# A hybrid decoder step on one core: cached rotary keys turned without a swap product, and five smaller moves

### Which function is being tuned?

```
krope = concat(past_krope, k_rope_new)                 # cached rotary keys are stored unrotated
k = rmsnorm(concat(latent @ w_uk, krope)) * g          # one root per position and head
k_rope = x * cos + swap(x) * sin                       # swap: (x1, x2) -> (-x2, x1)
scores = q . k ; softmax ; values from the latent
mk, mv = memory keys and values: rmsnorm(mem) @ w_xk, @ w_xv     # 256 memory tokens
```

### What does the change do?

- The cached keys are turned without a swap product. DVE makes two arrays at pair 5, keys times gain times cosine (`krC`) and keys times gain times sine (`krS`). `rotary` multiplies the first by the turned query and the second by its swapped partner, with the sign in the query. The sample's query stage makes that partner: two more DVE operations of 32 columns, one more small product on PE, four more masked copies (`qblk`), and `qbs` grows from 16 to 32 columns.
- The first two samples' key queries (`seq_in`) are written before the rotary ones.
- The memory keys' first unit is copied by ACT at pair 5 and split by DVE at pair 6; in the first layer ACT waits before it for the sums of squares, whose buffer it fills, and the root's power moves to pair 6.
- POOL reads a sample's page numbers before it waits for `lat_used`.
- Parts 18 and 20 move from pairs 1 and 3 of sample 3 to pairs 4 and 5.
- `query_sums` runs one unit later; those of the last two heads stand behind the first raw scores.
- `gvs_n` shares the memory of `krN`, and ACT waits for `gvs_out` before it writes `krN` for sample 0.

```diff
-          12: (2, 0), 14: (2, 2), 13: (2, 3), 15: (2, 6), 16: (2, 7), 17: (3, 0), 18: (3, 1), 19: (3, 2), 20: (3, 3), 21: (3, 6), 22: (3, 7),
+          12: (2, 0), 14: (2, 2), 13: (2, 3), 15: (2, 6), 16: (2, 7), 17: (3, 0), 19: (3, 2), 18: (3, 4), 20: (3, 5), 21: (3, 6), 22: (3, 7),
...
-        gvs_n = sb("gvs_n", [B, 256])
+        gvs_n = krN[0:B, 0:8, :].rearrange("p g c -> p (g c)")
...
# POOL
                 for b in range(1, B):
+                    at_page = page_numbers(mybir.EngineType.Pool, b * PAGES)
                     wait_ge(sems["lat_used"], at["lat_used"].free())
-                    load(page_numbers(mybir.EngineType.Pool, b * PAGES), b % 2, range(PAGES))
+                    load(at_page, b % 2, range(PAGES))
                     maximum()
...
# ACT, keys
-                        if mem and l == 0 and pair == 5:
+                        if mem and pair == 5:
+                            if l == 0:
+                                act.wait_ge(sems["ssum_ready"], 2)
+                            split_units(1, hi_mk)
+                        if mem and l == 0 and pair == 6:
                             power(P, NM + 2)
-                        if mem and pair == 6:
-                            split_units(1, hi_mk)
...
                         if pair == 3:
+                            if b == 0:
+                                act.wait_ge(gvs_out, 16 * (l + 1))
...
# DVE, the sample's queries
                         step(v.tensor_scalar(s_cos, s_norm, cos_s, None, ALU.mult))
+                        step(v.tensor_scalar(q_sin, s_norm[:, 0, :], sin_s, None, ALU.mult))
...
-                        freed(v.scalar_tensor_tensor(s_rot, tile()[0:QK, 0:64].rearrange("p (n c) -> p n c", n=2), sin_s, s_cos, ALU.mult, ALU.add))
+                        step(v.scalar_tensor_tensor(s_rot, t.rearrange("p (n c) -> p n c", n=2), sin_s, s_cos, ALU.mult, ALU.add))
+                        freed(v.scalar_tensor_tensor(q_swap, t[:, 0:32], cos_s, q_sin, ALU.mult, ALU.subtract))
...
                 freed(v.tensor_copy(qt[:, :, :, :], tile()[:, 0:64].rearrange("p (c h b) -> p c b h", c=2, h=H)))
+                key_queries(0)
+                key_queries(1)
                 t = tile()
+                q_turned, q_other = (t[:, c:c + 32].rearrange("p (h b) -> p b h", h=H) for c in (0, 32))
                 for j in range(4):
-                    ins = v.tensor_scalar(qblk[:, :, j, :], t[:, 0:32].rearrange("p (h b) -> p b h", h=H), hm[:, j:j + 1], None, ALU.mult)
+                    step(v.tensor_scalar(qblk[:, :, 0, j, :], q_turned, hm[:, j:j + 1], None, ALU.mult))
+                    ins = v.tensor_scalar(qblk[:, :, 1, j, :], q_other, hm[:, j:j + 1], -1.0, ALU.mult, ALU.mult)
...
-                prepare(0)
-                prepare(1)
+                rotary_queries(0)
+                rotary_queries(1)
...
# DVE, keys
                         elif n == 5:
+                            t = tile().rearrange("p (g n) -> p g n", g=4)
+                            cos4, sin4 = (con[:, c:c + 512].rearrange("p (g n) -> p g n", g=4) for c in (C_COS4, C_SIN4))
-                            freed(v.tensor_scalar(krC[:, :, :], tile().rearrange("p (g n) -> p g n", g=4), gain[:, G_KR4:G_KR4 + 1], None, ALU.mult))
-                            tell("kr_scaled")
+                            step(v.scalar_tensor_tensor(krC[:, :, :], t, gain[:, G_KR4:G_KR4 + 1], cos4, ALU.mult, ALU.mult))
+                            freed(v.scalar_tensor_tensor(krS[:, :, :], t, gain[:, G_KR4:G_KR4 + 1], sin4, ALU.mult, ALU.mult))
+                            tell("kr_rot")
                             if b:
                                 values(before)
...
                         elif n == 6:
-                            step(v.tensor_tensor(krS[:, :, :], krC[:, :, :], con[:, C_COS4:C_COS4 + 512].rearrange("p (g n) -> p g n", g=4), ALU.mult))
+                            if mem:
+                                split_unit(hi_mk)
                             wait("kr_sq")
-                            v.tensor_reduce(ssr[:, :], krQ[:, :, :], AXX, ALU.add)
-                            freed(v.tensor_tensor(krC[:, :, :], tile().rearrange("p (g n) -> p g n", g=4),
-                                                  con[:, C_SIN4:C_SIN4 + 512].rearrange("p (g n) -> p g n", g=4), ALU.mult))
-                            step(v.tensor_tensor(krS[:, :, :], krS[:, :, :], krC[:, :, :], ALU.add))
-                            tell("kr_rot")
-                        elif n == 7 and mem:
-                            if l == 0:
-                                newton(P, NM + 2, rBm[:, :])
-                            split_unit(hi_mk)
+                            step(v.tensor_reduce(ssr[:, :], krQ[:, :, :], AXX, ALU.add))
+                        elif n == 7 and mem and l == 0:
+                            newton(P, NM + 2, rBm[:, :])
...
# PE
-                ready(mm(bank()[:, 0:32], rep[0:QK, :], s_rot[:, 0, :], start=True, stop=True))
+                mm(t[:, 0:32], rep[0:QK, :], s_rot[:, 0, :], start=True, stop=True)
+                ready(mm(t[:, 32:64], rep[0:QK, :], q_swap, start=True, stop=True))
...
-                        ins = mm(t[:, 16 * g:16 * g + 16], krS[:, g, :], qbs[:, b % 2, :], start=True, stop=True)
+                        ins = product(t[:, 16 * g:16 * g + 16], [(krC[:, g, :], qbs[:, b % 2, 0:16]), (krS[:, g, :], qbs[:, b % 2, 16:32])])
...
-                        if n == 6:
-                            wait("kr_scaled")
-                            ready(product(bank(), [(swap4, krC[:, :, :])]))
...
-                    if i:
-                        query_sums(i - 1)
+                    if i > 1:
+                        query_sums(i - 2)
...
                 raw_scores((0,))
+                query_sums(H - 2)
                 query_sums(H - 1).then_inc(sems["xq_stat"], 1)
```

More of the change, by code:

```diff
@@ L92 @@
     gate_in=0, gate_la=0, gate_dec=0, qbd_ready=0, att_ready=0, gvs_ready=0, gst_ready=0, gla_state=0, gla_raw=0, mix_side=0,
-    kr_scaled=0, kr_rot=0, dec_max=0, dec_in=0, dec_sum=0, olat_ready=0, km_raw=0, km_stat=0, km_ready=0,
+    kr_rot=0, dec_max=0, dec_in=0, dec_sum=0, olat_ready=0, km_raw=0, km_stat=0, km_ready=0,
     xq_raw=0, xq_stat=0, xk_ready=0, xv_sum=0, head_out=0, x_in=0, x_p=0, x_t=0, hot_q=0, xs_in=0, hot_p=0, xs_out=0, xo_ready=0,
@@ L154, in decoder @@
         qt = sb("qt", [P, 2, B, H])
-        qblk = sb("qblk", [P, B, 4, H])
+        qblk = sb("qblk", [P, B, 2, 4, H])
         snew = sb("snew", [P, B, H])
@@ L169, in decoder @@
         qg = sb("qg", [NOPE, H, B])
-        qbs = sb("qbs", [P, 2, 16])
+        qbs = sb("qbs", [P, 2, 32])
         sprod = sb("sprod", [QK, H, B])
@@ L224, in decoder @@
         s_raw, s_sq, s_norm, s_cos, s_rot = (within(m, c, 2, H * B)[0:QK] for c in (720, 784, 848, 912, 976))
+        q_sin, q_swap = s_raw[:, 0, :], s_raw[:, 1, :]
         xS, xP = within(qkA_f, 0, 4, 2, NM), within(sq_f, 0, 4, 2, NM)
@@ L383, in _ @@
                                pstate_nat[bass.ds(l, 1), :, :, :].rearrange("a b j c -> (a b) j c")).then_inc(copied, 16)
+                at_page = page_numbers(mybir.EngineType.Pool, 0)
                 wait_ge(sems["lat_used"], at["lat_used"].free())
                 wait_ge(sems["z_ready"], 15 * l + 8)
-                load(page_numbers(mybir.EngineType.Pool, 0), 0, range(PAGES))
+                load(at_page, 0, range(PAGES))
                 wait_ge(sems["gvs_ready"], l + 1)
-                pool.dma_start(gvs, gvs_n[:, :]).then_inc(gvs_out, 16)
+                pool.dma_start(gvs, gvs_n).then_inc(gvs_out, 16)
                 wait_ge(sems["z_ready"], 15 * l + 15)
@@ L848, in _, with key_queries, rotary_queries @@
                 dve.wait_ge(con_in, 16)
-                def prepare(b):
+                def key_queries(b):
                     step(v.tensor_copy(wuq_b[:, b % 2, :, 256:260], qt[:, :, b, :]))
                     tell("seq_in")
-                    step(v.tensor_copy(qbs[:, b % 2, :], qblk[:, b, :, :].rearrange("p j h -> p (j h)")))
+                def rotary_queries(b):
+                    step(v.tensor_copy(qbs[:, b % 2, :], qblk[:, b, :, :, :].rearrange("p s j h -> p (s j h)")))
                     tell("rot_in")
@@ L912, in _ @@
                         tell("s_ready")
-                        freed(v.tensor_copy(gvs_n[:, :], tile()[0:B, 0:256]))
+                        freed(v.tensor_copy(gvs_n, tile()[0:B, 0:256]))
                         tell("gvs_ready")
                 freed(v.tensor_copy(qt[:, :, :, :], tile()[:, 0:64].rearrange("p (c h b) -> p c b h", c=2, h=H)))
+                key_queries(0)
+                key_queries(1)
                 t = tile()
+                q_turned, q_other = (t[:, c:c + 32].rearrange("p (h b) -> p b h", h=H) for c in (0, 32))
                 for j in range(4):
-                    ins = v.tensor_scalar(qblk[:, :, j, :], t[:, 0:32].rearrange("p (h b) -> p b h", h=H), hm[:, j:j + 1], None, ALU.mult)
```

(9 more changed lines are left out.)

1 line of the change is left out of this document (added).

### What did one profiled run look like?

One profiled execution on the slowest core, in us unless ns is written; L12 is line 12 of the kernel. 1 busy time (PEld: TensorE's weight loads), 2 busy tenths in 40 slices (PEclk: granted clock), 3 DMA queues, 4 the chain that ended last, 5 costly groups with the idle time before them and its releaser, 6 DMA issues.

```text
span 1305.4 us, 24181 instructions
## 1 busy us (share of the span) xinstructions
PE 1227.1 (94%) x9292; PEld 1093.5 (84%) x9292; DVE 819.2 (63%) x1392; ACT 510.7 (39%) x908; POOL 200.6 (15%) x343
## 2 busy tenths in 40 slices
PE   4999989988999999999999999899799899999998
PEld 4976766767988799999999677577699878999998
DVE  5576675757674776654555667657658658766432
ACT  4241322434343455643432223232433425565331
POOL 1242333220100000000012713224100000000000
PEclk8999989998999999999999899899899999999999
DMA  8724655571458745555474446456435795545542
GB/s 324 246 60 145 184 173 173 167 262 66 162 200 357 314 167 189 178 179 191 173 263 171 143 120 220 138 154 212 177 130 197 274 367 208 181 168 188 190 169 94
DMA packets 76625, 250.41 MB, mean 192 GB/s; under 512 B 11440, under 2 KB 46592, under 8 KB 55904
## 3 DMA queue, kind: packets, MB, share of 16 engines
q1 hardware_dynamic: 60976, 196.14, 42.4%
q0 software_dynamic: 13424, 45.47, 10.7%
q10 hardware_dynamic: 2112, 7.26, 1.4%
HBM read 241.60 MB, written 7.46 MB: 191 GB/s over the span
## 4 chain that ended last, share of the span: by engine, by line
PE 76%; DVE 10%; issue 4%; DMA 4%; ACT 3%; PEld 1%; POOLq 1%; POOL 0%; DVEq 0%; ACTq 0%; PEldq 0%
PE ps L1445 48%; PE ps L1454 17%; PE ps L1719 2%; DMA big<-in_pages 2%; DMA ring<-in_units 2%; DVE ring_r L759 2%; DVE ssn L1085 1%; PE ps L1903 1%; PE ps L1881 1%; PEld ps L1445 1%; DVE xg_r L775 1%; DMA xT<-in_xt 1%; PE ps L1678 1%; PE ps L1679 1%; PE ps L1731 1%
## 5 line engine op out<-in xcount | busy, mean ns | idle before, releaser
L1445 PE MATMUL ps<-qkA_r,ring_r 128*128 128x264 f32 x880 | 252.4, 287 | 0.0
L1454 PE MATMUL ps<-wuq_b,latT 128*128 128x260 f32 x1024 | 247.8, 391 | 3.0 <-DVEq L723 2.1
L1454 PEld LDWEIGHTS ps<-wuq_b,latT 128*128 128x128 f32 x1024 | 191.4, 192 | 45.6 <-issue 13.9
L373 POOL DMA_DIRECT2D big<-in_pages x256 | 138.9, 543 | 241.0 <-issue 225.4
L1445 PEld LDWEIGHTS ps<-qkA_r,ring_r 128*128 128x128 f32 x880 | 168.6, 192 | 0.0
L1445 PE MATMUL ps<-big_r,ring_r 128*128 128x264 f32 x512 | 145.5, 284 | 0.0
L759 DVE TENSOR_TENSOR ring_r<-ring,latT_r 128x2048 fp32r<-128x2048 f32 x42 | 96.3, 2292 | 53.8 <-ACT latT_r L451 52.7
L451 ACT ACTIVATE qkA<-ps 128x512 f32<-128x512 f32 x86 | 51.2, 596 | 188.0 <-PE ps L1454 187.8
L451 ACT ACTIVATE latT_r<-ring 128x2048 fp32r<-128x2048 f32 x42 | 80.5, 1917 | 102.7 <-DMA ring<-in_units 102.7
L1445 PE MATMUL ps<-xg_r,latT_r 128*128 128x264 f32 (+1 forms) x384 | 111.0, 289 | 0.0
L1445 PE MATMUL ps<-qkA_r,latT_r 128*128 128x264 f32 x320 | 94.9, 297 | 15.1 <-DVE xg_r L775 14.8
(11 more groups left out here) (371 smaller groups left out, 2939.9 us busy)
## 6 DMA issues: line engine op xcount, KB each, us to landing
ring<-in_units SPq DMA_DIRECT2D x136, 1024.0 KB, 4.9
big<-in_pages POOLq DMA_DIRECT2D x256, 144.0 KB, 3.3
latT<-in_pages SPq DMA_DIRECT2D x256, 128.0 KB, 2.5
big<-in_units SPq DMA_DIRECT2D x12, 1024.0 KB, 10.7
mat<-in_mats POOLq DMA_DIRECT2D x2, 2048.0 KB, 11.5
mat<-in_units SPq DMA_DIRECT2D x4, 1024.0 KB, 7.9
xg<-in_memt SPq DMA_DIRECT2D x2, 1024.0 KB, 5.7
out_mk<-latT ACTq DMA_DIRECT2D x2, 1024.0 KB, 3.9
```

Source lines behind the costliest of these rows:

```text
L373: pool.dma_start(lat[:, s, pg, :], pages[bass.ds(at_page[pg] * DEPTH + l, 1), :, 256:544] .rearrange("a p n -> p (a n)")).then_inc(lat_in[ ...
L1445: ins = mm(out, a(i, k), b(j, k), start=first and k + n == 0, stop=last and k == KD - 1 and n == 2)
L1454: ins = mm(out, a, b, start=i == 0, stop=i == len(pairs) - 1)
```

### What were the times without the change?

| | us |
|---|---|
| median of 3 runs | 1309.65 |
| lowest and highest run | 1308.57, 1309.74 |
| the profiled execution's own time | 1307.04 |
| its span | 1305.4 |
| PE, DVE, ACT, POOL busy | 1227.1, 819.2, 510.7, 200.6 |
| chain that ended last: PE, DVE, issue, DMA | 76%, 10%, 4%, 4% |

### What was predicted before the run?

PE, busy 94% of the span, was taken as the bound, its idle time lying in the two decode stages. Gains of 17.5 and 14.9 us by layer, together 32.4, take 1309.65 to 1277.3; range 1271 to 1281 (chance 0.58).

### Did it help?

The kernel now needs 2.3% less time.

The changed kernel takes 1276.97 us, the median of 4 executions (1276.01 to 1289.23), where the kernel before takes 1309.7 beside it: ratio 0.9769, 95% interval 0.9742 to 0.9796. The forecast was 1277.3. In a later set six executions had a median of 1279.89 (1278.13 to 1286.07), ratio 0.9765 (0.9748 to 0.9782).

What follows compares the result with a forecast made beforehand.

Steps and rivals of the forecast that it cites:

- Swap product against rotary: Each sample: swap product of 0.86 us out, eight rotary instructions of 0.80 in; 0.06 gained, 0.2 a layer.
- Start and sample 0: Decode start: PE's stop for the swap product goes; part 7 starts 5.1 us earlier, 4.5 in second layer, less 0.2 each.
- Sample 3: PE's 3.76 us wait before the values shrinks to 1.96; with half the low clock's price, 3.0 a layer.
- POOL: Page loads from sample 5: reading page numbers ahead takes 1.06 us off the chain; 1.1 a layer, lower bound 0.
- Memory keys: PE starts the first memory unit 5.5 and 3.4 us earlier; with the clock, 6.8 and 4.8 by layer.
- Query sums: PE's 1.50 us idle at the first query sums goes, since unit 2 is split by then: 1.5 a layer.
- (a): POOL's first maximum keeps an absolute time, not following DVE's call; 2 to 3 a layer lost, about 1282; chance 0.16.
- (b): Memory stage waits for second unit, last maximum or ring load, not the split; half of 11.6 goes, 1283; chance 0.11.
- (c): Clock stays at 2.4 GHz in sample 3 and at second layer's start; more gain, 1271 to 1268; chance 0.07.
- (d): PE falls to 1.2 GHz where 16-column products replace the swap product; slower, 1312 to 1405; chance 0.04.
- (e): Every stall is followed by another as long, so the change does nothing; 1309; chance 0.04.
- The signs that the prediction named: Among them: no wait before pair 7 in sample 0, `rotary` 1.6 us, first memory unit within 1 us of `rotary`.

Runs made afterwards that it cites:

- parts_back: The changed kernel with gate parts 18 and 20 back at pairs 1 and 3 of sample 3: 1288.85 us.
- swap_back: The changed kernel with the old rotary rows again (swap product, four DVE operations behind it, eight rotary products): 1290.44 us.
- mem_back: The changed kernel with the first memory unit copied by ACT at pair 6 and split by DVE at pair 7 again: 1292.14 us.
- part 17 alone: The changed kernel with gate part 17 moved from sample 3, pair 0, to sample 2, pair 4: 1279.37 us.
- changed_again: The changed kernel itself, unaltered, run as the base of a later set: median 1279.89 us over six executions.

### Why was the prediction right, step by step?

The mechanisms were right in the main and the sum was right; two errors of opposite sign stand in it. Without the clock it forecast 27.1 (32.4 less its clock terms 1.2, 1.2, 1.5 and 1.4), and 19.2 came in the means, 22.9 in the profiled pair. For the clock it forecast 5.3, and 11.1 came in the means, 7.1 in the profiled pair. That they cancel is luck.

- **Swap product against rotary.** 0.06 of gain a sample was forecast, about 0 came: 0.81 + 0.86 before, 1.70 after. The rule of the Trainium skill ("TensorE: Matmul & The Clock Gate", LDWEIGHTS) that a load takes its columns over 1.2 GHz gives an estimate of 16 x 0.107 = 1.71 for sixteen loads, and the trace agrees (1.70); for eight it gives 0.86, and the trace has 0.81.
- **Start and sample 0.** 4.9 and 4.3 forecast, 5.2 and 6.1 less 3.4 of clock measured; by the two runs, 8.6 to 8.8 for the whole rotary edit, against 0.4 + 5.1 + 4.5 - 0.4 = 9.6. Near it.
- **Sample 3.** The 1.96 that stays was 1.93, and taking half of the clock's price was right in the profile (2.9 and 3.2 for 3.2). In parts_back the same stretch costs 2.9 and 2.3. For the whole kernel the account is less clear: undoing it costs 1.0 of rest where 3.6 was forecast, a figure that the column makes too small, and 6.4 of clock where 2.4 was forecast.
- **POOL.** 2.2 forecast, 2.7 by the run. The trace divides it unevenly, 2.9 and 0.2; the landing, whose lower bound of 0 I kept, gave 1.36 in the first layer.
- **Memory keys.** The forecast of the first unit's start was right: against the values of sample 7 it comes 5.8 and 3.4 earlier, for 5.5 and 3.4. In the first layer DVE's split ends at 290.62, and PE, 10.2 ahead of before at pair 6 where DVE is 9.1 ahead (reduction at 293.14 and 284.06), waits 1.86 for it. What failed there is the 1.5 for the clock "which goes": the two units took 14.00 for 13.20. In the second layer it came: 11.45 for 13.13. The term is over-sized as the price of the memory edit: by the run that undoes it, 4.9 without the clock for 8.9. The waits that this run brings back are 5.79 - 1.86 = 3.9 and 2.15, 6.1 in sum. The difference from 5.8 + 3.4 fits the four DVE operations that the rotary edit took away ahead of the split (in swap_back they are back, and the split starts at 291.88 for 288.34), so the term counted part of the rotary edit as its own.
- **Query sums.** 3.0 forecast, 0.6 by the run. The step "PE goes on" was right at the place and not followed to the next wait: `area_r` took 1.8 of it back. The prediction asks of a stall what is late next, and here it did not.
- **Not in it:** the fall in sample 5, -1.7 a layer in the profile.

The signs that the prediction named came, except that in the first layer PE idles 1.86 ahead of the first memory unit.

Of the rivals, (a) falls: the first maximum moved with the request (5.9 again). (b) falls at its place, since PE waits for the split in mem_back, though its price was nearer to what the term gave. (c) came in the second layer's start only (3.4 of clock for the 3 it gave); in sample 3 the clock fell in both layers. (d) names something that exists: PE's clock falls behind small products, in this profile in sample 5 of either layer, not wherever the rotary rows stand. Three other profiles have one such fall in sample 0 too. But swap_back has the fall in sample 5 with the old rows, so the edit is not needed for it. (e) is out by the interval.

What stays open: why undoing the memory split, the parts or the page numbers costs 4.4 to 7.8 of clock in the means, when its own place explains one or two falls (the rotary rows and the query sums cost 1.2 and 2.4); and how much of what parts 18 and 20 give reaches the end.

### What carries over to other kernels?

Keep two accounts: time without work, and time at the low clock. A stall is worth its length plus the fall that follows it, where one follows. Low clock that lies in a wait costs nothing, so look where it falls before you subtract it. Where a stall is taken away, follow the lead to the next wait on the same engine and ask whether a second chain is due at nearly the same time: part 17 alone moved PE's wait from one chain to the other and gained nothing. When a total agrees with a forecast, check its terms before trusting the method.

### What did the runs show of the hardware?

The clock falls without any idle time. It does at pair 1 of sample 5, behind 4.3 us of small products, and in the input projections. There PE's timeline and the windows of the changed kernel are:

```profile
54.04 3.16 PE L1470 MATMUL ps<-area,mat 128*96 128x8 f32 x40
57.13 0.59 PE L1461 MATMUL ps<-qkA_r,sq_r 128*128 128x264 f32 x1
```

```profile
58.00:59.00 1.00, 1.00 (x6) 1.00 (x6) 1.00 (x1) 0.06 (x1) 0.07 (x1) 0.50 1.07 382
59.00:60.00 1.00, 1.00 (x7) 1.00 (x6) 1.00 (x1) 0.00 (x0) 0.00 (x0) 0.50 1.05 403
```

PE is full, and the dense products behind the forty of 8 columns run at 0.50, 0.22 us apart where a little later they are 0.12 apart. The profile of before has 1.00 there, at the same DMA rate (402 GB/s at 59 to 60 us), so that rate alone does not bring the fall; it falls in the second layer instead (698 to 701), again right behind these forty products. Over the fourteen profiles the fall comes behind them at 19 of 28 places, and at 23 of 28 at the start of the decode stage, behind sixteen products of 8 columns on 64 rows and eight more small ones (this is pair 0 at 3.18 above). So a run of products of few columns goes ahead of the fall here as in sample 5; why it comes at some of these places and not at the others, no run tells, and no run takes these forty away. The falls differ from execution to execution (the other profile of the changed kernel, of changed_again, has none behind the forty), and they are most of the spread of this kernel: 13.2 us over ten executions, 4.1 when the losses are taken off.
